# Summing two modulation rows on TensorE in four column groups, with the weights loaded through ScalarE's queue

**Profile.** One profiled execution on the slowest core, in us unless ns is written; L12 is line 12 of the kernel. 1 busy time (PEld: TensorE's weight loads), 2 busy tenths in 40 slices (PEclk: granted clock), 3 DMA queues, 4 the chain that ended last, 5 costly groups with the idle time before them and its releaser, 6 DMA issues.

```text
span 1723.4 us, 20190 instructions
## 1 busy us (share of the span) xinstructions
PE 1587.8 (92%) x7099; PEld 1103.9 (64%) x7099; DVE 1162.8 (67%) x1144; ACT 696.5 (40%) x638; POOL 259.4 (15%) x302
## 2 busy tenths in 40 slices
PE   2999999999999967999999999999999999999990
PEld 2788888887777736566656655745466666655650
DVE  5788888888777887565655755653566655655646
ACT  3222222222364253454635635542444534544522
POOL 0000000000011403123213213211123112212200
PEclk8899999999999977999999999999999999999995
DMA  8233333334336968999999999998899999999967
GB/s 296 76 96 104 95 96 96 97 88 141 101 121 221 339 222 337 379 422 421 422 421 422 423 421 422 422 418 322 342 415 421 422 421 421 419 420 421 406 246 282
DMA packets 169990, 520.23 MB, mean 302 GB/s; under 512 B 13467, under 2 KB 105627, under 8 KB 118747
## 3 DMA queue, kind: packets, MB, share of 16 engines
q1 hardware_dynamic: 158012, 486.13, 71.8%
q0 software_dynamic: 11936, 33.57, 5.4%
HBM read 509.42 MB, written 19.14 MB: 307 GB/s over the span
## 4 chain that ended last, share of the span: by engine, by line
PE 64%; DMA 16%; DVE 10%; issue 5%; ACT 4%; POOL 0%; SPq 0%; ACTq 0%; POOLq 0%; DVEq 0%
PE ps L1764 22%; PE ps L1776 12%; DMA craw<-in_w_down_dram 12%; PE ps L1608 8%; PE ps L1610 8%; PE ps L1609 8%; ACT csplit L695 2%; DVE csplit L1135 2%; DMA ada_ring<-in_ada_w_dram 1%; PE ps L1791 1%; DVE acc L879 1%; DMA prow<-in_cf_conv_dram 1%; PE ps L1801 1%; DVE yt L1349 1%; DMA gbc<-in_moe_post_g_dram 1%
## 5 line engine op out<-in xcount | busy, mean ns | idle before, releaser
L1135 DVE TENSOR_TENSOR csplit<-craw,csplit 128x2048 fp32r<-128x2048 f32 x192 | 440.0, 2293 | 318.1 <-ACT csplit L695 318.0
L1764 PE MATMUL ps<-csplit,xe 128*128 128x512 f32 x2304 | 555.8, 398 | 21.4 <-DVE xe L1234 21.4
L1764 PEld LDWEIGHTS ps<-csplit,xe 128*128 128x128 f32 x2304 | 435.9, 191 | 122.6 <-issue 27.8
L695 ACT ACTIVATE csplit<-craw 128x2048 fp32r<-128x2048 f32 x192 | 367.0, 1913 | 278.3 <-PE ps L1764 110.8
L1608 PE MATMUL ps<-hT,split 128*128 128x512 f32 x576 | 227.2, 394 | 2.7 <-DVE hT L894 2.5
L1776 PE MATMUL ps<-craw,xs 128*64 128x512 f32 x1024 | 226.8, 595 | 0.0
L1609 PE MATMUL ps<-hT,split 128*128 128x512 f32 x576 | 224.6, 390 | 0.0
L1610 PE MATMUL ps<-hT,split 128*128 128x512 f32 x576 | 224.6, 390 | 0.0
L914 DVE SCALAR_TENSOR_TENSOR cv<-v,pcol,cv 128x512 f32<-128x512 f32 x240 | 180.3, 751 | 7.3
L1776 PEld LDWEIGHTS ps<-craw,xs 128*64 128x64 f32 x1024 | 70.9, 137 | 135.5 <-issue 133.6
L1608 PEld LDWEIGHTS ps<-hT,split 128*128 128x128 f32 x576 | 108.5, 188 | 27.4 <-issue 3.8
(11 more groups left out here) (317 smaller groups left out, 1578.4 us busy)
## 6 DMA issues: line engine op xcount, KB each, us to landing
craw<-in_w_gu_dram SPq DMA_DIRECT2D x256, 1024.0 KB, 19.9
craw<-in_w_down_dram SPq DMA_DIRECT2D x128, 1024.0 KB, 18.9
raw<-in_w_in_dram SPq DMA_DIRECT2D x72, 512.0 KB, 3.8
ada_ring<-in_ada_w_dram POOLq DMA_DIRECT2D x32, 512.0 KB, 5.6
ada<-in_ada_w_dram SPq DMA_DIRECT2D x8, 1024.0 KB, 22.9
yt<-y_rows SPq DMA_DIRECT2D x8, 1024.0 KB, 11.9
raw<-in_sc_out_dram SPq DMA_DIRECT2D x8, 512.0 KB, 5.0
raw<-in_cf_out_dram SPq DMA_DIRECT2D x8, 512.0 KB, 3.6
```

The source lines that it names most:

```text
L695: act.activation(csplit[q][:, 0, :], craw[slot][:, :], ACT.Copy).then_inc(c_hi, 1)
L1135: dve.tensor_tensor(csplit[q][:, 1, :], craw[slot][:, :], csplit[q][:, 0, :].bitcast(F32), ALU.subtract).then_inc(c_lo, 1)
L1764: last = pe.matmul(ps[:, b, :], stand[:, a, k, :], csplit[q][:, w, col:col + HALF], start=False, stop=(end and a == 1))
```

**Timings so far.**

| | before |
|---|---|
| median of 3 runs | 1724.51 us (1723.22 to 1724.95) |
| the profiled execution's own time | 1725.16 us |
| its span in the trace | 1723.4 us |
| TensorE (matmul) busy | 1587.8 us, 92% |
| VectorE busy | 1162.8 us, 67% |
| ScalarE busy | 696.5 us, 40% |
| DMA | 520.23 MB, mean 302 GB/s |
| mean granted clock of TensorE | 0.963 |

**Task.**

```python
D_MODEL, SEQ, DEPTH, N_EXPERTS, TOP_K, N_MOD = 1024, 512, 1, 32, 4, 6

def reference(x, c, ada_w, ada_b, mix_pre_g, ...):
    c_act = jax.nn.silu(c)
    for l in range(DEPTH):
        mod = (c_act @ ada_w[l] + ada_b[l]).reshape(bsz, N_MOD, 1, d)      # ada_w: (1024, 6144)
        shift1, scale1, gate1, shift2, scale2, gate2 = (mod[:, i] for i in range(N_MOD))
        h = rms_norm(x, mix_pre_g[l]) * (1.0 + scale1) + shift1
        y = mixer(h, w_in[l], ...)                                         # w_in: (1024, 9216)
        x = x + gate1 * rms_norm(y, mix_post_g[l])
        h = rms_norm(x, moe_pre_g[l]) * (1.0 + scale2) + shift2
        y = moe(h, w_router[l], ...)                                       # 32 experts, top 4
        x = x + gate2 * rms_norm(y, moe_post_g[l])
    return x
```

**Modification.** The eight loads of `ada1` leave the sync engine's queue and become the first instructions of ScalarE. VectorE's eight operations on `acc1` are gone. TensorE now multiplies each `ada1` block itself as it lands: `cact[:, k]`, broadcast to 32 columns, is the stationary operand, and the four 512-column parts of the block go to four groups of 32 array columns and so to four groups of 32 partitions of one PSUM bank, where the eight blocks are accumulated. ScalarE copies that bank to `mrow`, four transposes bring the values onto the partitions, and VectorE's add reads them from bank 6 in their new order.

```diff
@@ allocation
-        acc1 = at("acc1", o_cv, [P, 2 * D])
+        mrow = at("mrow", o_cv, [P, HALF])
@@ semaphores
-        acc1_step = sem("acc1_step")
+        mrow_done = sem("mrow_done")
@@ sync engine
-            for k in range(KC):
-                sp.dma_start(ada1[:, k, :], ada_w[0, k * P:(k + 1) * P, 0:2 * D]).then_inc(ada1_full[k], 16)
@@ ScalarE, first instructions
+            for k in range(KC):
+                act.dma_start(ada1[:, k, :], ada_w[0, k * P:(k + 1) * P, 0:2 * D]).then_inc(ada1_full[k], 16)
             act.wait_ge(x_full, 16)
...
             hi(0, 0)
             hi(1, 1)
+            act.wait_ge(mod_mm, 1)
+            act.activation(mrow[:, :], ps[:, 7, :], ACT.Copy).then_inc(mrow_done, 1)
@@ VectorE
-            dve.wait_ge(cond_step, 4)
-            for k in range(KC):
-                dve.wait_ge(ada1_full[k], 16)
-                if k == 0:
-                    dve.tensor_scalar(acc1[:, :], ada1[:, k, :], cact[:, k:k + 1], None, ALU.mult).then_inc(acc1_step, 1)
-                else:
-                    dve.wait_ge(acc1_step, k)
-                    dve.scalar_tensor_tensor(acc1[:, :], ada1[:, k, :], cact[:, k:k + 1], acc1[:, :], ALU.mult, ALU.add).then_inc(acc1_step, 1)
             lo(0, 0)
             lo(1, 1)
 
-            dve.wait_ge(mod_mm, 1)
-            dve.tensor_tensor(mod1[:, :, :], ps[:, 7, 0:2 * KC].rearrange("p (a k) -> p a k", a=2),
-                              pcol[:, :, R_SHIFT1:R_SHIFT1 + 2].rearrange("p k a -> p a k"), ALU.add).then_inc(mod_step, 1)
+            dve.wait_ge(mod_mm, 2)
+            dve.tensor_tensor(mod1[:, :, :].rearrange("p a (h b) -> p a h b", h=2),
+                              ps[:, 6, :].rearrange("p (b a h r) -> p a h b r", b=4, a=2, h=2)[:, :, :, :, 0],
+                              pcol[:, :, R_SHIFT1:R_SHIFT1 + 2].rearrange("p (h b) a -> p a h b", h=2), ALU.add).then_inc(mod_step, 1)
@@ TensorE, behind the transposes of x
-            pe.wait_ge(acc1_step, KC)
-            for m in range(2 * KC):
-                last = pe.matmul(ps[:, 7, m:m + 1], acc1[:, m * P:(m + 1) * P], ones[:, 0:1], start=True, stop=True)
+            pe.wait_ge(cond_step, 4)
+            for k in range(KC):
+                pe.wait_ge(ada1_full[k], 16)
+                for q in range(4):
+                    last = pe.matmul(ps[q * 32:(q + 1) * 32, 7, :], cact[:, k:k + 1].broadcast_to((P, 32)),
+                                     ada1[:, k, q * HALF:(q + 1) * HALF], start=(k == 0), stop=(k == KC - 1))
+            last.then_inc(mod_mm, 1)
+            pe.wait_ge(mrow_done, 1)
+            for b in range(4):
+                last = pe.transpose(ps[:, 6, b * P:(b + 1) * P], mrow[:, b * P:(b + 1) * P], ident[:, :])
             last.then_inc(mod_mm, 1)
```

**Predicted.** The path to the modulated input, begun at 48.81 us, was taken as the bound: transposes near 29, matmuls 10 us to near 39, then 2.5 us to near 41.5. The 7.3 us gained, one for one, gave 1717.2 us, range 1711.5 to 1722.5.

**Effect.** Run time stayed within half a per cent, up by 0.18%.

| | before | after |
|---|---|---|
| median of 20 runs each | 1724.86 us | 1727.57 us |
| ratio after / before | | 1.0018, 95% interval 1.0010 to 1.0025 |
| profiled execution's own time | 1725.16 us | 1724.94 us |
| its span | 1723.4 us | 1723.0 us |
| VectorE busy, 0 to 60 us | 36.30 us | 17.10 us |

The change made the kernel slower by 1.7 to 4.3 us (the interval times 1725 us), 0.18% in the middle, where 7.3 us less was forecast. "Within 0.2%" had a chance of 0.12 in the prediction. The two profiled spans can't show this, since single executions of one kernel differ by several us; what the traces show without such scatter is the order of the first 60 us. VectorE lost 19 us of work there and the projection still began 1.72 us later.

The account below looks back on a forecast made before the run.

Parts of the forecast that it names:

- Within 0.2%: Whole kernel: the outcome that its time stays within 0.2% of before; chance 0.12, against faster 0.80 and slower 0.08.
- VectorE's eight operations and TensorE's partition sum end last and go: Before the first projection: removes 1.20 + 7 x 2.36 us on VectorE and 7.00 us on TensorE; input began at 48.81.
- The 64 new matmul records cost 10 us, at least 7.6: TensorE, behind the transposes of x: 64 added records of 512 columns take 7.6 to 13.6 us, taken as 10.
- The estimate from the router's short records: TensorE: router records of 128 columns in four groups cost 0.053 us each, so 0.21 for 512; ideal quarter 0.12.
- Copy, transposes and add take 2.5 us: Behind the new matmuls: the copy, four transposes and the add before the modulated input, an estimated 2.5 us.
- x lands 4 us later and the transposes end near 29: Weights share the DMA engines with x, landed at 8.74 before; 4 us later moves the transposes' end from 24.7 to near 29.
- ScalarE's copy may stand behind two splits: ScalarE: two splits' data landed at 40.88; loads now start earlier, but if not, about 5 us gain would be left.
- An earlier or later start moves the end by as much: TensorE is busy all the time from about 60 us, so an earlier start counts one for one as an earlier end.
- Slower is most likely if the four groups don't overlap: TensorE: 64 x 0.475 = 30.4 us follow the transposes, input begins at 62, time 1738 us; slower had chance 0.08.

**Why the prediction was wrong: the rows of parameters, not x and not the sums.**

**The main cause.** The eight weight transfers moved to ScalarE's queue and so ran beside x and the parameter rows instead of behind them. The last parameter row then landed at 35.4 us instead of 18.1, and everything that TensorE does to x and to the modulation stands behind it. With the queue moved alone the input of the first projection began at 66.35 us instead of 48.81, and the kernel took 1741.36 us instead of 1725.17; with the sums on TensorE alone it began at 44.27 and took 1721.43. Both together gave 50.53, and 1727.57 us against 1724.86. With the weights on ScalarE's queue but issued only when x and the rows were there, the rows landed at 15.2 us, the input began at 44.75, and the kernel took 1722.53 us: the company of the weights costs the time, not the queue.

**How x is delayed.** Between 7 and 12 us the two queues moved 180 and 179 packets, those of x 4 KB and those of the weights 8 KB, so x had 0.74 of 2.08 MB and came at 18.44 instead of 8.74. With the weights cut to 4 KB pieces the counts were again equal, 270 and 270, the bytes 1.11 and 0.97 MB, and x landed 12.4 us after its issue instead of 17.6. The counts stay equal and the bytes follow the packet size. The Trainium skill says the same of the mechanism (DMA: Bandwidth & Descriptors, section "Queues, rings and completion order"): each DMA engine goes round the queues that have work for it and switches at packet boundaries, and the queues of the sync engine and of ScalarE are rings on the same 16 engines. This trace agrees, with 180 packets against 179. The Trainium skill puts typically 9 to 17 descriptors, the single pieces of a transfer, into the packet that an engine finishes before it switches; this trace shows turns of a single row instead, as worked out below.

**How the rows are delayed further.** The rows are ten transfers on the sync queue: seven of one row, one of 2, one of 3 and at last one of 31. They came 17 us after x although they are only 176 KB, which is 0.4 us at 420 GB/s. One transfer made most of that: by the semaphore records in the trace the first twelve rows had landed by 24.6 us, and the 31 others landed at 35.4. Cut into 16 and 15 rows, the same bytes landed at 26.6 us, and the kernel took 1719.27 us. Sixteen more rows in a transfer of their own cost 0.42 us. So 31 rows are served far more slowly than 16 or 15. The Trainium skill (DMA: Bandwidth & Descriptors, section "Why a DMA increments its semaphore by 16 and not by 1") states that a transfer is shared by the largest number of engines, up to 16, that divides the slowest dimension, of those longer than 1, on both of its sides; by that rule 31 rows, a prime, go through a single engine, 16 rows through 16 and 15 rows through 15. The trace agrees in its count of landings. Once x was there, the rows' semaphore took 13 landing records from the DMA engines in the changed kernel, which is 7 + 2 + 3 and a single one for the 31 rows. With these cut into 16 and 15 it took 43, which is 7 + 2 + 3 + 16 + 15, and with 16 more rows in a transfer of their own 29, which is 13 + 16.

A lone engine at work also shows in the rates. In the kernel that issued the weights only when the rows were there, these are the 40 slices of 0.05 us between 10 and 12 us:

```profile
GB/s 82 0 0 82 0 0 82 0 0 82 0 0 82 0 0 82 0 0 0 82 0 0 82 0 0 82 0 0 82 0 0 82 0 0 82 0 0 82 72 82
```

One row of 4 KB about every 0.155 us is 26 GB/s, a sixteenth of the 423 GB/s that all engines together reached in the kernel before between 19 and 25 us. Beside the weights that engine was slower still with the rows. These are the packets from 19 to 35 us of the changed kernel, and of the one with the 31 rows cut; the last number less the one before it is the count of packets of 4 KB, 38 and 13:

```profile
DMA packets 2461, 4.86 MB, mean 304 GB/s; under 512 B 102, under 2 KB 1965, under 8 KB 2003
DMA packets 3943, 5.71 MB, mean 357 GB/s; under 512 B 136, under 2 KB 3446, under 8 KB 3459
```

In the changed kernel 15 of the 38 came between 25 and 32 us, one every 0.47 us, which is what a row of 4 KB and a packet of 8 KB take together at 26 GB/s. So on this engine each row waited for one packet of the weights.

The 31 rows held back the weights in turn. In the kernel before, each block of weights left 16 landing records, 15 of them together and the last 7.5 to 8.6 us later (the last block: 30.23 and 37.70 us). It cost nothing there, since VectorE took up the blocks without a gap until 41.3 us. With the sums on TensorE and the loads back on the sync queue it did cost: of the last block, 15 parts were there at 30.2 us, and the matmuls waited for the sixteenth until 38.05. That kernel with the 31 rows cut was not run.

**The steps of the forecast, one by one.**

- *VectorE's eight operations and TensorE's partition sum end last and go.* Right: 17.7 us and 7.00 us (at a granted clock of 0.50) were gone, and with the queue left alone the input began 4.5 us earlier.
- *The 64 new matmul records cost 10 us, at least 7.6.* They took 7.05 us, 0.11 us each, when the weights were all there. Four column groups overlapped: an ordinary record of this length, 475 ns, is about four times as long. The estimate from the router's short records was too dear, in part because their mean, 0.053 us, mixes two granted clocks: 16 of them took 1.05 to 1.08 us where the clock was about 0.5, and 0.64 us at 1.00. The latter is 0.16 for 512 columns, still above 0.11.
- *Copy, transposes and add take 2.5 us.* From the end of the matmuls at 48.75 to 50.53 it was 1.8.
- *x lands 4 us later and the transposes end near 29.* This step failed, twice. x landed 9.7 us later. The 4 us were worked out from no row; equal shares of the bytes come near them (4.5 us with the weights in 4 KB pieces), but x had a third. And the wait on the parameter rows, which stands in TensorE's program ahead of the transposes and held TensorE until 18.06 already in the kernel before, was not in the sum at all. It ended at 35.44. The transposes ended at 41.7, 12.7 us after the forecast; 3.7 us came back from the two terms above, and 50.5 against 41.5 is what was left.
- *ScalarE's copy may stand behind two splits.* True with the loads on the sync queue (41.10 to 42.16), not in the changed kernel, whose splits were done at 44.4.
- *An earlier or later start moves the end by as much.* Right within the intervals: in the seven kernels of the experiments the start moved by -4.5, +17.5, +10.4, -6.2, +2.95, -5.7 and -4.1 us against the kernel before, and the ratios mean -4, +18, +10.5, -5, +2.6, -7 and -3 us of 1725.
- *Slower is most likely if the four groups don't overlap.* The kernel was slower, and not in this way. That the parameter rows could come late was no rival of the prediction.

What stays open: 1.72 us of the measured +2.7 us (1.7 to 4.3) is seen in the first 60 us. The rest is within the interval, and no stretch of the two traces was found that shows it.

**What to carry to other kernels.**

Moving a large load to a second queue added no bandwidth here (415 GB/s from both queues between 7 and 12 us, 423 from one alone between 19 and 25 us of the kernel before). It takes from whatever the first queue carries, packet by packet, so the queue with small packets loses most. Before giving a big transfer an earlier place, list every small transfer that something waits for, not only the large one, and look at the chain of waits for a DMA that already ends last. A transfer of 31 rows is slow by itself and much slower in company: cut it into 16 and 15, or let the big load wait.

**What the runs showed of the hardware that was not expected.**

- Four f32 matmuls of 128x512 in four groups of 32 array columns, eight records, took 0.88 us together at a granted clock of 1.00 (7.05 us for eight such sets), and 1.93 us from start to end in the run whose granted clock was 0.50 there (36 to 42 us).
- A queue's share of the DMA engines went by its packets: with packets of 4 KB it had 0.74 of 2.08 MB against packets of 8 KB, and 1.11 of 2.08 MB against packets of 4 KB.
- A transfer of 31 rows of 4 KB landed 8.8 us later than the same rows as 16 and 15, beside another queue's load. With no weights under way the last of these rows was there at 15.2 us, 5.1 us after the other parameter rows, and with 8 MB of weights behind it in the same queue at 18.1.
- An engine that issues many large loads is held up by it: ScalarE issued eight blocks in 4.2 us, but for sixteen transfers of half a block it needed until 17.9 us, and the last ones took 2.4 us each.
